# Mirrored second halves in an encoder layer on eight cores: the neighbour token moves to the end and drops out of the last projection and the stores

## The edit

In a second half the whole sequence is laid out backwards (token 2047 first), and the taps 0 and 2 of the convolution trade places in that core's constants. The neighbour is then the last of the 1025 tokens on every core. `QL` ends at 1024, so the last quarter of the down projection, the last row sums, the final scaling and the stores have a third group of 256 columns; the output tensor shrinks accordingly, and the host turns the second halves round again. `QA`, the groups of attention, stays at 257; the first three quarters keep `QG`, and the residual tiles keep 1025 columns.

```diff
-QL = [(0, 384), (384, 384), (768, 257)]
-QA = QL
+QA = [(0, 384), (384, 384), (768, 257)]
+
+QL = [(0, 384), (384, 384), (768, 256)]
...
-    outT = nc.dram_tensor("outT", [D * Q], F32, kind="ExternalOutput").ap()
+    outT = nc.dram_tensor("outT", [D * 1024], F32, kind="ExternalOutput").ap()
...
-        q0 = half * 1023
         m = dict(shared)
-        order = np.r_[q0:q0 + Q, 0:q0, q0 + Q:T]
+
+        order = np.arange(T) if half == 0 else np.arange(T)[::-1]
+        if half:
+            m["cst"] = cst.copy()
+            m["cst"][:, CS_CW:CS_CW + 88] = cst[:, CS_CW + 176:CS_CW + 264]
+            m["cst"][:, CS_CW + 176:CS_CW + 264] = cst[:, CS_CW:CS_CW + 88]
...
-    return np.concatenate(tokens)[half:half + 1024]
+    return np.concatenate(tokens)[::-1] if half else np.concatenate(tokens)
```

## The computation

```python
x = x + hybrid_mixer(rms_norm(x, g_mix_norm), ...)             # MLA + differential attention, gated, no masks
x = x + memory_cross_attention(rms_norm(x, g_cross_norm), ...) # 256 memory tokens
x = x + conv_ffn(rms_norm(x, g_ffn_norm), ...)
return rms_norm(x, g_final)

def conv_ffn(h, w_up, conv_w, conv_b, w_down):
    u = depthwise_conv(h @ w_up, conv_w, conv_b)   # width 3 over tokens, centred, zero padded
    gate, val = jnp.split(u, 2, axis=-1)           # 5632 channels each
    return (jax.nn.silu(gate) * val) @ w_down
```

## Where the time went without the edit

| what | value |
|---|---|
| time, median of 3 runs | 2539.25 us (2529.72 to 2550.69) |
| profiled execution: its own time | 2530.92 us |
| profiled execution: span of the slowest core | 2529.4 us (cores 2523.5 to 2529.4) |
| TensorE busy | 2412.5 us, 95% of the span |
| VectorE / ScalarE / GpSimd busy | 49% / 36% / 5% |
| mean granted TensorE clock of a core | 0.983 to 0.984 |
| chain that ended last, by engine | PE 93%, DMA 3%, DVE 1%, ACT 1%, issue 1% |
| HBM read / written | 292.53 MB / 8.40 MB |

### One profiled run, no edit

One profiled execution on the slowest core, in us unless ns is written; L12 is line 12 of the kernel. 1 busy time (PEld: TensorE's weight loads), 2 busy tenths in 40 slices (PEclk: granted clock), 3 DMA queues, 4 the chain that ended last, 5 costly groups with the idle time before them and its releaser, 6 DMA issues.

```text
span 2529.4 us, 45585 instructions; the slowest of 8 cores (2523.5 to 2529.4 us)
## 1 busy us (share of the span) xinstructions
PE 2412.5 (95%) x18109; PEld 1593.0 (63%) x18160; DVE 1235.8 (49%) x2162; ACT 900.7 (36%) x1285; POOL 134.7 (5%) x223
## 2 busy tenths in 40 slices
PE   3889999899999999999999999999999999999995
PEld 1334446577777777666666666666666666666664
DVE  3545457344444444344333335664466356536644
ACT  2332211378788877312111337320122012102232
POOL 0000002000000000000000000000000000000011
PEclk8899999999999999999999999999999999999998
DMA  9220412100001000265655740444344444554435
GB/s 215 89 88 3 67 34 47 32 9 9 9 9 34 9 6 2 51 127 90 114 102 122 155 85 2 75 76 87 64 76 85 75 68 77 89 87 77 76 63 134
DMA packets 38655, 171.94 MB, mean 68 GB/s; under 512 B 3760, under 2 KB 11312, under 8 KB 29872
## 3 DMA queue, kind: packets, MB, share of 16 engines
q0 software_dynamic: 28656, 131.94, 30.5%
q1 hardware_dynamic: 9792, 37.08, 4.9%
HBM read 292.53 MB, written 8.40 MB: 119 GB/s over the span
## 4 chain that ended last, share of the span: by engine, by line
PE 93%; DMA 3%; DVE 1%; issue 1%; ACT 1%; DVEq 0%; SPq 0%; ACTq 0%
PE ps L809 24%; PE ps L821 12%; PE ps L687 9%; PE ps L629 8%; PE ps L477 7%; PE ps L602 5%; PE ps L706 4%; PE ps L694 4%; PE ps L443 4%; DMA xst<-xkv 3%; PE ps L610 2%; PE ps L612 2%; PE ps L545 1%; PE ps L574 1%; PE ps L414 1%; PE ps L718 1%
## 5 line engine op out<-in xcount | busy, mean ns | idle before, releaser
L809 PE MATMUL ps<-h,wslg 128*128 128x342 bf16 (+1 forms) x4224 | 615.8, 308 | 0.0
L809 PEld LDWEIGHTS ps<-h,wslg 128*128 128x128 bf16 x4224 | 409.7, 97 | 205.1
L985 ACT ACTIVATE pT<-ps 128x768 bf16<-128x768 f32 (+1 forms) x576 | 417.8, 739 | 80.7 <-PE ps L612 42.2
L1107 ACT ACTIVATE cbuf<-ubuf,cst 128x1025 f32<-128x1025 f32 x88 | 109.3, 1242 | 550.9 <-DVE ubuf L1139 550.9
L821 PE MATMUL ps<-aT,wslg 128*128 128x342 bf16 (+3 forms) x1848 | 270.0, 308 | 0.0
L821 PEld LDWEIGHTS ps<-aT,wslg 128*128 128x128 bf16 x1848 | 179.1, 97 | 89.8
L687 PE MATMUL ps<-hA,wslg 128*128 128x342 bf16 (+1 forms) x1440 | 224.2, 308 | 0.0
L629 PE MATMUL ps<-dv,pT 128*128 128x129 bf16 (+1 forms) x2304 | 195.4, 221 | 1.6
L629 PEld LDWEIGHTS ps<-dv,pT 128*128 128x128 bf16 (+1 forms) x2304 | 158.0, 105 | 43.1 <-issue 11.3
L687 PEld LDWEIGHTS ps<-hA,wslg 128*128 128x128 bf16 x1440 | 139.6, 97 | 69.4
L602 PE MATMUL ps<-dqm,dk 128*128 128x384 bf16 (+1 forms) x768 | 175.4, 310 | 5.0 <-DVE cqn L1314 3.8
(11 more groups left out here) (241 smaller groups left out, 2743.0 us busy)
## 6 DMA issues: line engine op xcount, KB each, us to landing
wslg<-wflat POOLq DMA_DIRECT2D x103, 512.0 KB, 6.2
wslg<-wflat POOLq DMA_DIRECT2D x23, 1024.0 KB, 12.9
wslg<-wflat POOLq DMA_DIRECT2D x28, 704.0 KB, 7.4
xst<-xkv SPq DMA_DIRECT2D x16, 1024.0 KB, 10.1
wsl<-wflat POOLq DMA_DIRECT2D x11, 1024.0 KB, 10.2
xa<-xq SPq DMA_DIRECT2D x2, 2050.0 KB, 17.5
xb<-xq SPq DMA_DIRECT2D x2, 2050.0 KB, 16.6
wxkv<-wflat POOLq DMA_DIRECT2D x4, 1024.0 KB, 20.9
```

What stands on the lines that cost most here:

```text
L809: m = pe.matmul(ps[:, b, 0:n], lhsT=wv[:, kc, :], rhs=h3[:, kc, c0:c0 + n], start=kc == 0, stop=kc == KC - 1)
L985: act.activation(out=pT[:, u % 4, :, 0:n], in_=ps[:, u % 2 * 2:u % 2 * 2 + 2, 0:n], func=AF.Exp, scale=float(64.0 ** -0.5 if kind == "d" e ...
```

## Forecast, written ahead of the run

TensorE was taken to set the time up to 2502 us, then the third group's stores the end. Taking 14 to 15 us off the median of 2539 and leaning a little lower gave 2523 us, range 2512 to 2536.

## On the chip

Change in run time: -0.62%.

| what | before | after |
|---|---|---|
| time, median of 10 runs | 2535.06 us | 2517.73 us |
| ratio after to before, 95% interval | | 0.9938 (0.9918 to 0.9957) |
| profiled execution: span of the slowest core | 2529.4 us | 2514.2 us |
| spans of the cores | 2523.5 to 2529.4 us | 2511.3 to 2514.2 us |
| TensorE busy | 2412.5 us | 2416.6 us |

A forecast was written before the change was run, and what follows sets the result against it.

The forecast's parts named there:

- The size: Third group's last stores: 2.10 MB at 45 us per MB take 5.9 us on 16 engines, not 19.9; 14 us less.
- The time itself: Whole kernel: 14 to 15 us off the earlier median of 2539, leaning lower: 2523 us, range 2512 to 2536.
- TensorE's part: Third group's matmuls, last down projection: one of 257 columns less in 192 matmuls, worth about 0.1 us.
- The reason: Third group's stores: rows beginning 1,028 bytes apart, at odd multiples of 4, were said to cost 155 ns each.
- The way to slower: Third group's stores: short rows cost 250 ns, partitions 16,384 bytes apart colliding in memory; 12 us more, time 2551 us.

## Review

### Why the prediction was right

**The main cause.** The stores of the third and last token group wrote rows of 1,028 bytes, 1,028 apart in DRAM, so that all but one beginning and one end in 16 lay off the multiples of 64 bytes. Such a row cost 155 ns of a DMA engine on the mean; a row of 1,024 bytes, 1,024 apart, costs 48. (Rows that begin and end at such multiples are called clean below; a beginning or end elsewhere is odd.) Writing these 2,048 rows is the last thing the kernel does, and once they are issued nothing else runs: the time from the end of the last issue to the end of the span fell from 18.6 to 4.3 us, 14.3 of the 15.2 us by which the span shrank. With the mirrored order and the narrow compute kept and the old stores put back, the kernel took 2535.55 us, ratio 1.0005 (0.9993 to 1.0016) to the kernel before: the stores are all of the gain, to within 0.07% of the time.

**The size: right.** The prediction took the bytes of the last 30 us and the time that DMA engines were busy with them, found 45 engine us per MB for clean rows and 151 for those of 257 columns, and concluded 14 us less, with 15 as the other bound. Measured are 15.2 us between the spans and 15.7 (10.9 to 20.8) by the ratio, and 46 engine us per MB in the last 15 us of the changed kernel.

**The time itself** was put at 2523 us and is 2517.73. Most of the miss is the base: the sum was taken off 2539.25, the median of the three runs known then, and over ten runs the kernel before has 2535.06: 4.2 us of the 5.3.

**TensorE's part: right.** One column less of 257 in the last group's matmuls was put at 0.1 us; the last 143 matmuls took 15.66 us instead of 15.79, and the layout and narrow compute together gain at most 0.07% of the time.

**The reason: half of it.** The prediction blamed where the rows begin: at odd multiples of 4 (in fact at every multiple of 4 in turn), while rows 1,536 and 1,024 bytes apart begin evenly. Where the rows lie does decide, and not their bytes: in the changed kernel with its rows of 1,024 bytes set 1,028 apart, a row cost 149 ns and the kernel took 2532.89 us, no gain at all. But such rows also end oddly, and ends count. The kernel before with its rows of 1,028 bytes set 1,088 apart, so that each begins at a multiple of 64 and ends 4 bytes past one, took 2525.46 us (ratio 0.9965), 103 ns a row; with those rows cut to 1,024 bytes at the same distance, in the changed kernel, it was 47 ns and 2520.49 us (ratio 0.9944). No run has rows that begin oddly and end evenly, so that a beginning costs anything by itself is not shown. The forecast did not need the distinction: rows of 1,024 bytes, 1,024 apart, put beginnings and ends right at once, and the price of the old rows was read from the trace. And an even beginning need not be a multiple of 512 or 256: 64 is as good.

**The way to slower: did not come.** It supposed that rows cost by being short, and that partitions 16,384 bytes apart collide in memory, at an assumed 250 ns a row. Rows in the changed kernel lie just so and cost 48 ns; at 1,088 bytes, with partitions 17,408 apart, they cost 47.

**What stays open.** The parts do not add up simply. On the mean of the eight cores a clean row takes 49 ns. A row that only ends oddly costs 57 more (95 to 116 ns in all by core); one that begins and ends oddly costs 67 more where rows are 1,284 bytes apart (102 to 130 ns, one execution) and 99 more where they are 1,028 apart (138 to 158). That near neighbours make it worse is measured; by what mechanism is not, and whether odd rows would cost as much if one core alone stored was not tried. The price is not there from the first row on either: with rows of 1,028 bytes at 1,088 one core moved its first 0.54 MB at the clean price and the bulk at 2.5 times that. Nor is it settled whether the block that counts is 32 bytes: stores of 1,536-byte rows that begin at multiples of 32 landed within 3.9 to 4.1 us on all cores, those at multiples of 16 in 4.2 to 6.0.

### What to carry to other kernels

Look at the stores that have nothing behind them, and compare their landing times per byte with those of other stores in the same kernel: 18.7 us for 642.5 KB beside 3.3 for 576 showed the whole gain before anything was changed. Lay out rows in DRAM so that both ends fall on multiples of 64 bytes, with a padded distance or one element less in a row. If the odd element must be stored, the padded distance alone gave about half of the gain here (2525.46 against 2517.73 us, from about 2535), without touching the computation.

### What the runs showed of the hardware

Four bytes too many, at the end of a row of 1,024 bytes whose start is at a multiple of 64, more than double what the row costs to store: 103 ns of a DMA engine against 47, on the mean of 2,048 rows. The cost builds up: on one core the first 0.54 MB of such rows went at 47 us per MB, the bulk behind them at 120. The distance between rows with odd beginnings and ends matters as well: 120 ns at 1,284 bytes, 149 at 1,028, though the rows lie alike to a block of 64. In the Trainium skill, "DMA: Bandwidth & Descriptors" says under "How a descriptor splits into AXI transactions" that an aligned transfer goes in transactions of 256 bytes and one for what is left over. By that account, if a row is priced by transactions, an estimate for 1,028 bytes is five in place of four, 59 ns in place of 47; 103 were measured, so in these stores to DRAM the left-over costs far more than its share.
